# First FFN inputs of a fused decoder step: inverse root applied ahead of the adaLN factors, scale and shift in one step per tile and token half, first products placed between adaLN groups

### Which function is being tuned?

```python
def rmsnorm(x, g):                      # over D = 1024
    return x * rsqrt(mean(x * x, -1) + 1e-6) * g

def modulate(h, shift, scale):
    return h * (1 + scale[:, None, :]) + shift[:, None, :]

def swiglu(h, w_in, w_out):             # w_in 1024 x 5632, w_out 2816 x 1024
    a, b = split(h @ w_in, 2)
    return (silu(a) * b) @ w_out

ada = (silu(c) @ w_ada + b_ada).reshape(B, 9, 1024)
sh1, sc1, gt1, sh2, sc2, gt2, sh3, sc3, gt3 = ada
h = modulate(rmsnorm(x, g_ffn1), sh1, sc1)          # <- what the change is about
x = x + 0.5 * gt1 * swiglu(h, w_ffn1_in, w_ffn1_out)
h = modulate(rmsnorm(x, g_mix), sh2, sc2)
x = x + gt2 * token_mixer(h, ...)                   # gMLP + mLSTM
h = modulate(rmsnorm(x, g_ffn2), sh3, sc3)
x = x + 0.5 * gt3 * swiglu(h, w_ffn2_in, w_ffn2_out)
y = modulate(rmsnorm(x, g_final), shf, scf)
```

### What does the change do?

- VectorE multiplies each feature tile with `rr0` in one plain multiplication of 1032 columns (`scaled`), before the scale factors `gp` exist; for tiles 0 to 3 that stands between the adaLN groups 0, 1 and 2, 3.
- ScalarE then applies scale and shift together in one activation per piece (`shifted(k, half)`), first for the first half of the tokens of four tiles, then for the second half. The high part of B11 and B21 is made tile by tile (`x_high_k`), the low part too (`x_low_k`), and the first product on B11 and the first on B21 wait tile by tile.
- TensorE does products (1, 0) and (1, 1) between the adaLN groups: groups 0 to 3, product, groups 4 and 5, product, groups 6 and 7. The weights of the first three products are loaded ahead of adaLN groups 4 to 7.
- T3 is made before T2, and T2 as T3 + B11. In the first feature block product 5 (on T1) goes first, ahead of 6, 7, 4, 3; its result is gathered after that of 7.
- The low part of B22 is made by GpSimd.

```diff
-X_ORDER = ["B11", "B21", "T2", "T3", "T1", "T4", "B22"]
 X_PLACE = ["T1", "T4", "B22", "T3", "B11", "T2", "B21"]
 QUARTER = {"A11": 0, "A12": 1, "A21": 2, "A22": 3}
 NS = 9
 EARLY = 6
 GENERIC = 6
-X_HI_ORDER = ["B11", "T1", "B21", "T2", "T3", "T4", "B22"]
+HI_COUNT = {"B11": 4, "T1": 5, "B21": 9, "T2": 10, "T3": 11, "T4": 12, "B22": 13}
+LO_COUNT = {"B11": 4, "T1": 5, "B21": 9, "T2": 10, "T3": 11, "T4": 12}
+T_MADE = {"T1": 1, "T3": 2, "T2": 3, "T4": 4}
 
 
 def up_products():
 
     seq = [(1, 0), (1, 1), (1, 2), (2, 0), (2, 1), (2, 2)]
     for b in range(NF):
-        seq += [(i, b) for i in ((6, 7, 5, 4, 3) if b < 3 else (1, 6, 2, 7, 5, 4, 3))]
+        seq += [(i, b) for i in ((5, 6, 7, 4, 3) if b == 0 else (6, 7, 5, 4, 3) if b < 3 else (1, 6, 2, 7, 5, 4, 3))]
     return seq
 
 
@@ -268,7 +258,9 @@
         add(("ada", 2 * r + 1), 5)
         add(("adaT", 2 * r), 6)
         add(("adaT", 2 * r + 1), 7)
-    for t, (i, b) in enumerate(UPS):
+        if r in (1, 2):
+            add(("up", *UPS[r - 1]))
+    for t, (i, b) in enumerate(UPS[2:]):
...
+        def x_split(eng):
+            eng.wait_ge(*x_lo_done(LO_COUNT["T4"]))
+            eng.wait_ge(*x_lo_pool(1))
+
         def tile_load(sp, c):
             if c >= 3:
                 sp.wait_ge(*tile_kept(2 * (c - 3) + 1))
             else:
-                sp.wait_ge(*x_lo_done(7))
+                x_split(sp)
...
-                    sp.dma_start(op_raw[q][:, :], I["up_stream"][b][:, QUARTER[OP_OF[i]], :]).then_inc(early_in[q // 4].sem, 16)
+                    sp.dma_start(op_raw[q][:, :], I["up_stream"][b][:, QUARTER[OP_OF[i]], :]).then_inc(early_in[q // 3].sem, 16)
...
-                for g in range(LEAD_G):
+                for g in range(4):
                     ada_load(sp, g)
-                for q in range(4):
+                for q in range(3):
                     early_load(q)
+                for g in range(4, LEAD_G):
+                    ada_load(sp, g)
+                early_load(3)
                 raw_load(0)
...
+                pool.wait_ge(*x_hi_done(HI_COUNT["B22"]))
+                pool.tensor_tensor(x_lo["B22"][:, :, :], x_part("B22"), x_hi["B22"][:, :, :].bitcast(F32), ALU.subtract).then_inc(*x_lo_pool.up())
...
-                def shifted(k):
+                def shifted(k, half):
+
                     act.wait_ge(*t0_done(k + 1))
-                    for t0, w, s in ALL_PIECES:
-                        ins = act.activation(x0[:, k, t0:t0 + w], x0[:, k, t0:t0 + w], ACT.Identity, bias=ada[:, NORMS[0][1] + k, s:s + 1])
+                    if k % 4 == 0 and half == 0:
+                        act.wait_ge(*gp_made(k // 4 + 1))
+                    for t0, w, s in ([(0, TH, 0)], [(TH, SEQ - TH, 0), (SEQ, STOK, 1)])[half]:
+                        ins = act.activation(x0[:, k, t0:t0 + w], x0[:, k, t0:t0 + w], ACT.Identity, bias=ada[:, NORMS[0][1] + k, s:s + 1],
+                                             scale=gp[:, k, s:s + 1])
                     ins.then_inc(*h_made.up())
 
+                def x_high_k(o, k):
+                    act.wait_ge(*h_made.now())
+                    if o == "B21":
+                        act.wait_ge(*done("ada", LEAD_G - 1))
+                    act.activation(x_hi[o][:, k % 4, :], x0[:, k, 0:TH], ACT.Copy).then_inc(*x_hi_done.up())
+                    assert x_hi_done.n == HI_COUNT[o] - 3 + k % 4
...
                 for g in range(4):
                     ada_copy(act, g)
-                for k in range(2):
-                    shifted(k)
+                op_high(0)
+                for k in range(4):
+                    shifted(k, 0)
+                    x_high_k("B11", k)
+                op_high(1)
+                op_high(2)
+                for k in range(4):
+                    shifted(k, 1)
                 ada_copy(act, 4)
                 ada_copy(act, 5)
-                for k in range(2, 4):
-                    shifted(k)
-                x_high("B11")
+                x_high("T1")
                 ada_copy(act, 6)
                 ada_copy(act, 7)
-                for q in range(3):
-                    op_high(q)
-                x_high("T1")
-                for k in range(4, 6):
-                    shifted(k)
+                op_high(3)
                 s_copy(0)
-                for k in range(6, KT):
-                    shifted(k)
-                x_high("B21")
-                op_high(3)
                 s_copy(1)
+                for k in range(4, KT):
+                    shifted(k, 0)
+                    x_high_k("B21", k)
+                op_high(4)
+                s_copy(2)
+                for k in range(4, KT):
+                    shifted(k, 1)
+                op_high(5)
+                op_high(6)
+                sa_silu(0)
                 x_high("T2")
-                op_high(4)
-                op_high(5)
-                s_copy(2)
-                op_high(6)
+                op_high(7)
                 x_high("T3")
-                op_high(7)
-                x_high("T4")
-                sa_silu(0)
                 op_high(8)
                 sa_silu(1)
+                x_high("T4")
+                op_high(9)
                 x_high("B22")
-                op_high(9)
                 op_high(10)
...
                 def scaled(k):
                     if k == 0:
                         dve.wait_ge(*rr_done(NU))
-                    for t0, w, s in ALL_PIECES:
-                        ins = dve.scalar_tensor_tensor(out=x0[:, k, t0:t0 + w], in0=x0[:, k, t0:t0 + w], scalar=gp[:, k, s:s + 1],
-                                                       in1=rr0[:, t0:t0 + w], op0=ALU.mult, op1=ALU.mult)
-                    ins.then_inc(*t0_done.up())
+                    dve.tensor_tensor(x0[:, k, :], x0[:, k, :], rr0[:, :], ALU.mult).then_inc(*t0_done.up())
+
+                def x_low_k(o, k):
+                    dve.wait_ge(*x_hi_done(HI_COUNT[o] - 3 + k % 4))
+                    dve.tensor_tensor(x_lo[o][:, k % 4, :], x0[:, k, 0:TH], x_hi[o][:, k % 4, :].bitcast(F32), ALU.subtract).then_inc(*x_lo_done.up())
+                    assert x_lo_done.n == LO_COUNT[o] - 3 + k % 4
 
                 def x_low(o):
-                    dve.wait_ge(*x_hi_done(X_HI_ORDER.index(o) + 1))
-                    if o == "T2":
-                        dve.wait_ge(*t_made(2))
+                    dve.wait_ge(*x_hi_done(HI_COUNT[o]))
+                    dve.wait_ge(*t_made(T_MADE[o] if o in ("T1", "T4") else T_MADE[o] + 1))
                     dve.tensor_tensor(x_lo[o][:, :, :], x_source(o), x_hi[o][:, :, :].bitcast(F32), ALU.subtract).then_inc(*x_lo_done.up())
-                    assert x_lo_done.n == X_ORDER.index(o) + 1
+                    assert x_lo_done.n == LO_COUNT[o]
+
+                def t_raw(o, x, y, op):
+                    dve.tensor_tensor(x_raw[o][:, :, :], x, y, op).then_inc(*t_made.up())
...
-                for r in range(2):
-                    ada_keep(dve, 2 * r)
-                    ada_keep(dve, 2 * r + 1)
-                dve.wait_ge(*ada_kept(4))
-                factors(dve, 0, 0, 4)
+                ada_keep(dve, 0)
+                ada_keep(dve, 1)
                 for k in range(4):
                     scaled(k)
+                ada_keep(dve, 2)
+                ada_keep(dve, 3)
+                dve.wait_ge(*ada_kept(4))
+                factors(dve, 0, 0, 4, gp_made)
+                op_low(dve, 0)
+                for k in range(4):
+                    x_low_k("B11", k)
+                op_low(dve, 1)
+                op_low(dve, 2)
+                scaled(4)
                 ada_keep(dve, 4)
                 ada_keep(dve, 5)
-                dve.wait_ge(*h_made(4))
-                dve.tensor_tensor(x_raw["T1"][:, :, :], x_part("B12"), x_part("B11"), ALU.subtract).then_inc(*t1_made.up())
-                x_low("B11")
+                dve.wait_ge(*h_made(KT))
+                t_raw("T1", x_part("B12"), x_part("B11"), ALU.subtract)
+                scaled(5)
+                x_low("T1")
+                scaled(6)
+                scaled(7)
                 ada_keep(dve, 6)
                 ada_keep(dve, 7)
                 dve.wait_ge(*ada_kept(LEAD_G))
-                factors(dve, 0, 4, KT)
-                op_low(dve, 0)
-                for k in (4, 5):
-                    scaled(k)
-                op_low(dve, 1)
-                for k in (6, 7):
-                    scaled(k)
-                op_low(dve, 2)
-                dve.wait_ge(*h_made(KT))
-                dve.wait_ge(*t1_made(1))
-                dve.wait_ge(*done("ada", LEAD_G - 1))
-                dve.tensor_tensor(x_raw["T2"][:, :, :], x_part("B22"), x_raw["T1"][:, :, :], ALU.subtract).then_inc(*t_made.up())
-                x_low("B21")
+                factors(dve, 0, 4, KT, gp_made)
                 op_low(dve, 3)
+                for k in range(4, KT):
+                    x_low_k("B21", k)
+                op_low(dve, 4)
                 for kind in ("S1", "S2"):
```

(114 more changed lines are left out.)

### What did one profiled run look like?

One profiled execution on the slowest core, in us unless ns is written; L12 is line 12 of the kernel. 1 busy time (PEld: TensorE's weight loads), 2 busy tenths in 40 slices (PEclk: granted clock), 3 DMA queues, 4 the chain that ended last, 5 costly groups with the idle time before them and its releaser, 6 DMA issues. The chain is left out here.

```text
span 1386.2 us, 23979 instructions; the slowest of 8 cores (1372.0 to 1386.2 us)
## 1 busy us (share of the span) xinstructions
PE 1257.2 (91%) x9797; PEld 1218.7 (88%) x9797; DVE 1046.2 (75%) x1685; ACT 557.0 (40%) x860; POOL 203.8 (15%) x77
## 2 busy tenths in 40 slices
PE   2888999999999998999997896799999999779897
PEld 1688999999999998999997895689899798679897
DVE  4795999999999987689989876555646655776775
ACT  4741322232222233434544444543535425445563
POOL 0000000000000000000302043441121221223441
PEclk9799999999999999999998997899999999879999
DMA  8616665676675569865453042442553525648660
GB/s 274 201 49 180 155 166 167 158 179 152 170 178 144 170 170 275 261 226 180 135 157 129 1 166 102 152 146 77 182 145 138 175 77 196 244 130 269 221 230 34
DMA packets 67150, 227.42 MB, mean 164 GB/s; under 512 B 8408, under 2 KB 9560, under 8 KB 54368
## 3 DMA queue, kind: packets, MB, share of 16 engines
q1 hardware_dynamic: 67040, 225.88, 54.4%
HBM read 202.76 MB, written 23.09 MB: 163 GB/s over the span
## 5 line engine op out<-in xcount | busy, mean ns | idle before, releaser
L754 POOL TENSOR_TENSOR w_lo<-w_raw,w_hi 128x2048 fp32r<-128x2048 f32 x32 | 158.9, 4966 | 353.3 <-ACT w_hi L748 353.3
L2376 PE MATMUL ps<-x_hi_T,op_hi 128*128 128x258 f32 x704 | 199.8, 284 | 6.6 <-DVE u L1783 3.6
L2377 PE MATMUL ps<-x_lo_T,op_hi 128*128 128x258 f32 x704 | 199.8, 284 | 0.0
L2378 PE MATMUL ps<-x_hi_T,op_lo 128*128 128x258 f32 x704 | 198.4, 282 | 0.0
L2376 PE MATMUL ps<-dg_hi,dw_hi 128*128 128x258 f32 x616 | 176.7, 287 | 13.7 <-DVE dg_lo L1830 11.9
L2377 PE MATMUL ps<-dg_lo,dw_hi 128*128 128x258 f32 x616 | 175.3, 285 | 0.0
L2378 PE MATMUL ps<-dg_hi,dw_lo 128*128 128x258 f32 x616 | 175.3, 285 | 0.0
L2376 PE MATMUL ps<-x_hi_B,op_hi 128*128 128x258 f32 x528 | 152.2, 288 | 9.4 <-DVE hid L1792 5.1
L2377 PE MATMUL ps<-x_lo_B,op_hi 128*128 128x258 f32 x528 | 151.5, 287 | 0.0
L2378 PE MATMUL ps<-x_hi_B,op_lo 128*128 128x258 f32 x528 | 151.1, 286 | 0.0
L748 ACT ACTIVATE w_hi<-w_raw 128x2048 fp32r<-128x2048 f32 x69 | 129.8, 1901 | 33.3 <-DMA w_raw<-in_w_stream 33.2
(11 more groups left out here) (312 smaller groups left out, 3401.1 us busy)
## 6 DMA issues: line engine op xcount, KB each, us to landing
w_raw<-in_w_stream SPq DMA_DIRECT2D x69, 1024.0 KB, 6.0
tile_raw<-in_ada_tiles SPq DMA_DIRECT2D x56, 512.0 KB, 4.5
up_raw<-in_up_stream SPq DMA_DIRECT2D x22, 1024.0 KB, 7.5
dg_raw<-g_ops SPq DMA_DIRECT2D x77, 258.0 KB, 3.6
mid_raw<-in_ada_tiles SPq DMA_DIRECT2D x32, 512.0 KB, 4.3
dw_raw<-in_down_stream SPq DMA_DIRECT2D x44, 256.0 KB, 4.2
g_ops<-hid SPq DMA_DIRECT2D x34, 258.0 KB, 4.2
g_ops<-g_t SPq DMA_DIRECT2D x33, 258.0 KB, 7.8
```

The lines of the kernel that those rows point to most:

```text
L754: eng.tensor_tensor(w_lo[SLOT[i]][:, :], w_raw[SLOT[i]][:, :], w_hi[SLOT[i]][:, :].bitcast(F32), ALU.subtract).then_inc(*lo.up())
L2376: pe.matmul(out, sh, mh, start=(first and j == 0), stop=False, skip_group_check=more)
L2377: pe.matmul(out, sh, ml, start=False, stop=False, skip_group_check=more)
L2378: ins = pe.matmul(out, sl, mh, start=False, stop=(last and j == end), skip_group_check=more)
```

### How long did it take before?

| | us |
|---|---|
| device time, three runs | 1389.37, 1471.65, 1386.89 |
| median | 1389.37 |
| the profiled execution, span of the slowest core | 1386.2 |
| spans of the 8 cores in it | 1372.0 to 1386.2 |
| PE busy in it | 1257.2 (91%) |
| DVE busy | 1046.2 (75%) |
| ACT busy | 557.0 (40%) |
| POOL busy | 203.8 (15%) |

### What did the forecast say?

The prediction took the first 100 us as one chain of engines, with VectorE the limit from 60 to 100 us. 1388 us for undisturbed runs, minus about 3, gave 1385.0, range 1380.0 to 1390.5.

### What happened to the run time?

New time over old: 1.0069, so slower.

| | before | after |
|---|---|---|
| device time, median of 10 runs each, us | 1392.03 | 1397.54 |
| lowest of them | 1385.87 | 1394.12 |
| ratio, with its 95% interval | | 1.0069 [1.0036, 1.0102] |
| mean of the eight cores' spans over the runs compared | 1379.3 | 1386.5 |
| profiled execution: device time | | 1398.39 |

The kernel became slower by 0.7%. The 1379.3 us are the mean of 23 runs of the kernel before, made beside the first experiments. The slowest core alone scatters by several us from run to run. The mean over the cores is steadier, though the nine runs of the changed kernel that it comes from still lie between 1383.5 and 1390.2 us: 7.2 us more.

What follows compares the result with a forecast made beforehand.

Steps and rivals of the forecast that it cites:

- First product at 41.5 us: TensorE's first product on B11 starts near 41.5 us instead of 52.70, 11 us earlier; most of that isn't kept.
- Factors of tiles 4 to 7 near 60 and the first product on B21 near 63: Behind adaLN groups 4 to 7, now after two products: factors near 60 us, first product on B21 near 63 against 65.6.
- VectorE's work decides: Behind the first product on B21, VectorE sets the pace; it loses B22's 2.30 us and the multiplications that moved forward.
- I expect the first feature block to end 2 to 4 us earlier: End of the first feature block: VectorE's saved work, less idle waits and four small subtractions, brings 2 to 4 us.
- the waits for adaLN groups 4 and 5: Idle time VectorE pays while it waits for these groups, set against its saved work; no size given.
- GpSimd takes the 2.30 us: B22's low part goes to GpSimd, so VectorE loses 2.30 us of work.
- The later stop on a store of g moves along: The later stop of 7.66 us on a store of g moves along with the earlier end of the block.
- The other 1290 us aren't touched: The change acts on the first 100 us only; the remaining 1290 us stay as they are.
- The way to the other side that was named, B21 starting at 68: Chain for groups 4 to 7 runs late, B21 starts at 68 instead of 65.6, product 3 waits for GpSimd: 1392 us.

### Why was the prediction wrong?

The forecast was 1385 us, 3 us faster; measured was a ratio of 1.0069, interval 1.0036 to 1.0102, with the mean of the cores' spans 7.2 us longer.

The names used here: adaLN groups 4 to 7 are the matmuls that give shift and scale (the factors) of feature tiles 4 to 7, groups 0 to 3 those of the other tiles. Every operand is split in a high part, made by ScalarE, and a low part, made by VectorE. The input h has four blocks, B11 and B21 the first token half of feature tiles 0 to 3 and 4 to 7, B12 and B22 the second half. T1 to T4 are sums and differences of them; T3 is B22 - B12, T2 and T4 are made from T3. Product (i, b) is product i of feature block b of the up projection; 1 reads B11, 2 B21, 3 B22, 4 T4, 5 T1, 6 T2, 7 T3. Times are counted from the start of a core's span, medians of the eight cores in the profiled execution unless a core is named.

**Main cause.** The new order, in two places at once. The adaLN groups 4 to 7 stand behind products, so that the factors of feature tiles 4 to 7 come at 59.9 us instead of 51.5. And ScalarE brings the second token halves of these tiles last, behind the first halves and their high parts, so that T3, from which T2 and T4 are made, starts at 71.8 us, where T2, then the first combination to need all of h, started at 60.6 before. VectorE idles meanwhile: 15.6 us instead of 5.0 from the first factors to product (3, 0), the last of the first feature block, against 6.5 us that it was busy less. With the adaLN groups ahead of the products again, tiles 4 to 7 shifted whole and T3 made ahead of B21's low parts, and all else of the change kept, the kernel took 1.0010 of the time before (0.9993 to 1.0027), the first feature block ended at 96.9 us against 97.0 before and 101.1 in the changed kernel. Each alone brought back little (0.7 and 1.6 us at the block's end), because the other then set the pace. With the adaLN groups ahead, T3 still started at 71.1 us, behind ScalarE, which worked without a pause from 56.5 us (core 1) through the second halves; with the tiles whole, TensorE waited 7.8 us for B21, whose product (2, 0) started at 69.3 us, and had four products to do before it could use T2. How the loss divides between the two can't be said for that reason.

**Step by step.**

- First product at 41.5 us: right, 41.0. From the first factors to the end of the first shift, copy and subtraction of a half tile it took 2.3 us (core 2), estimated were about 2.
- Factors of tiles 4 to 7 near 60 and the first product on B21 near 63: right, 59.9 and 62.5.
- Behind the first product on B21, "VectorE's work decides", and "I expect the first feature block to end 2 to 4 us earlier": this step failed; the block ended 4.1 us later. That VectorE would have less to do was right (2.30 us of B22 and the multiplications gone: busy 44.0 us instead of 50.5, with 1.7 us in it in which T4's low part stood still beside GpSimd), but its waiting was mis-sized, and with it the limit. Named were the waits for adaLN groups 4 and 5, which are 3.2 us (core 2). Not counted were eight waits for single high parts from ScalarE (5.8 us in all), the wait behind the second halves (2.8 us) and the wait for (6, 0) (2.5 us). The forecast followed B21, but did not ask when T3, and with it T2, could start.
- Missed altogether: after (5, 0), which only fills 3 us, TensorE stood still for 5.5 us before (6, 0). Behind this the granted clock was 0.50, 1.2 GHz (core 1), and (6, 0) took 5.1 us instead of 3.1. With 40 matmuls put into the idle time the clock stayed at 1.00 and it took 3.1, but product (3, 0) still ended at 101.3 us: T4's low part on VectorE, started 1.9 us earlier, ended 0.3 us earlier, because of GpSimd (next point). The Trainium skill, TensorE: Matmul & The Clock Gate, section "What's actually happening", says that the clock gate goes by how busy the array has been and halves the clock when it has idled; the trace agrees, with 0.50 behind the idle time and 1.00 behind the filled one.
- "GpSimd takes the 2.30 us" of B22's low part: it took them at 4.6 us of its own and held VectorE up. T4's low part, with GpSimd's instruction beside it, took 3.6 to 4.7 us instead of 2.30. With the part put back on VectorE, product (7, 1) started at 107.1 us against 106.2 and ended at 110.3 against 110.6, as it ran at the full clock there; the ratio to the kernel before was 1.0056 (1.0027 to 1.0084). So the time shows no gain from this offload, and it was not the main cause of the loss.
- "The later stop on a store of g moves along": right; 7.1 us of idle time there against 7.5, 6.0 us later. Of the 6.4 us at the end of product (7, 1) about 5 were left at the end of the up projection; 1.3 of the 6.4 were (7, 1) itself, which took 4.6 us instead of 3.1.
- "The other 1290 us aren't touched": not settled. In the two profiled executions the delay was 4.5 to 5.3 us between 150 and 850 us, and 7.5 at the end; whether the last 2 us belong to the change isn't shown.
- The way to the other side that was named, B21 starting at 68, was not it: B21 started at 62.5, and product 3 did not wait for GpSimd, whose subtraction ended at 90.8 us, 7 us before (3, 0) started (core 2). The total of 1392 that was named for it is nearer to the outcome than the forecast, but by another mechanism.

**The arithmetic of the change is not to blame.** The inverse root first and scale and shift in one activation, with the old order kept, took 0.9989 of the time before (0.9971 to 1.0007). It saves VectorE 6.1 us of work up to product (3, 0), which became 6.4 us of waiting, most of it for ScalarE.

**Open.** Whether the slowest core loses more than the mean isn't shown: its median is 9.6 us longer against the runs that the ratio compares (1396.7 and 1387.1 us), but 7.5 us against the 23 other runs of the kernel before (1389.2), from which the 7.2 us of the mean come. The new places of T3 and of product 5 were never undone alone; with GpSimd's part and the halves of tiles 0 to 3 they cost about 1 us together.

### What carries over to other kernels?

Where several engines each work through a fixed list, an early start of the first product is worth nothing by itself: follow the operand that is ready last (here T2 and T4, sums that need all tokens of all tiles), and ask which engine's list it stands in, and behind what. Work taken from a busy engine is a gain only if what it waits for comes earlier as well; else it turns into idle time: 6.5 us less busy against 10.6 us of added waiting in the full change, 6.1 against 6.4 with the new arithmetic alone. And when one of two causes is undone and the time hardly moves, look at what sets the pace then, and undo both before either is cleared.

### What did the runs show of the hardware?

- VectorE's subtraction with two operands from SBUF stood still while GpSimd did its own, which also reads SBUF. T4's low part, 2.30 us alone, ended 2.16 us after GpSimd's instruction whether it had been started at 86.98 or at 89.01 us, and so took 5.97 or 3.96 us. The sum `u`, which reads one operand from PSUM, ran beside GpSimd at its usual 0.69 us. The Trainium skill, SBUF — State Buffer, section "Who interferes with whom", traces contention between the two engines to a shared port pair with an exclusive lock, and says that a VectorE instruction with two SBUF inputs contends with a GpSimd instruction that reads SBUF, while one with at most one SBUF input (outside the two-port modes) doesn't; the trace agrees on both. Moving VectorE's instruction forward gained almost nothing here: it started at 87.0 us instead of 88.9 and ended at 93.0 instead of 93.3 (medians of the eight cores).
- The same subtraction of 2064 columns took 2.30 us on VectorE and 4.6 us on GpSimd.
- A tile cut in halves cost ScalarE more: 508 and 8 columns took 1.01 us a tile (4.04 for four) and the 516 of the other half 0.8, where 1024 and 8 columns in one go took 1.44 (5.77 for four).
